# Every second low part of the weights on VectorE from the first weight on

### What does this kernel compute?

```python
mod = (silu(c) @ w_ada + b_ada)                  # six vectors of shift, scale, gate
x = x + g1 * hybrid_mixer(rms_norm(x) * (1 + sc1) + sh1, w_in, w_out, ...)
x = x + g2 * conv_glu_ffn(rms_norm(x) * (1 + sc2) + sh2, w_ffn_up, ..., w_ffn_down)
mod, mod_c = silu(c_2) @ w_mod + b_mod, silu(c_ctx) @ w_mod + b_mod
x = x + ga * token_mixer(..., w_in_2, w_a_up, w_b_up, w_o)
x = x + gm * (square(relu(modulate(x) @ w_ff1)) @ w_ff2)
```

### What was edited?

The flag that lets VectorE make the even parts' low parts is true from the start, and no longer set ahead of the MLP. `_make` then alternates from the first weight on: the first half of each loaded block goes to VectorE, the second to POOL. Nothing else differs: the list of steps, its order, the loads, the slots and the semaphores stay, and PE waits for VectorE's count of low parts where the part is even.

```diff
@@ -252,7 +252,7 @@
         self.raw_free = [[] for _ in range(RAW_SLOTS)]
         self.free = [self.never for _ in range(SPLIT_SLOTS)]
         self.block = None
-        self.vector_shares = False
+        self.vector_shares = True
 
     def add(self, view, groups, k_blocks, width=NW):
         for g in groups:
@@ -1447,7 +1447,6 @@
         m.r_pos = T("mlp_pos", [P, TT, NW])
         need("mlp")
         normed_activation(x_res, 5, "mlp", act_a, y[:, 0, :], [x_done])
-        W.vector_shares = True
         rows_free = [x_done]
         pos_free = [x_done]
 
```

### Where does the old version spend its time?

One profiled execution on the slowest core, in us unless ns is written; L12 is line 12 of the kernel. 1 busy time (PEld: TensorE's weight loads), 2 busy tenths in 40 slices (PEclk: granted clock), 3 DMA queues, 4 the chain that ended last, 5 costly groups with the idle time before them and its releaser, 6 DMA issues.

```text
span 3485.3 us, 33690 instructions
## 1 busy us (share of the span) xinstructions
PE 2971.7 (85%) x13180; PEld 2378.7 (68%) x13180; DVE 1934.0 (55%) x1931; ACT 1350.4 (39%) x1675; POOL 2083.3 (60%) x812
## 2 busy tenths in 40 slices
PE   0487968977499888988988998778999899999998
PEld 0465847756377767767766786556777688888886
DVE  6455447434555596997868334667453453333334
ACT  0333233333244433433355443444434443444442
POOL 0474324266399887988877996444888544444443
PEclk9998979978699998999999999889999899999999
DMA  8575344366577665665665876554676575555553
GB/s 334 216 273 177 126 145 146 113 241 247 190 253 253 212 217 194 220 216 201 227 217 191 280 272 217 173 184 167 250 270 235 187 271 178 185 181 181 184 197 138
DMA packets 165565, 728.08 MB, mean 209 GB/s; under 512 B 17544, under 2 KB 48976, under 8 KB 104096
## 3 DMA queue, kind: packets, MB, share of 16 engines
q1 hardware_dynamic: 77344, 512.60, 40.6%
q10 hardware_dynamic: 87072, 212.11, 18.6%
q0 software_dynamic: 992, 1.23, 0.2%
HBM read 704.40 MB, written 21.47 MB: 208 GB/s over the span
## 4 chain that ended last, share of the span: by engine, by line
PE 58%; DVE 21%; DMA 7%; POOL 6%; ACT 3%; issue 3%; ACTq 2%; SPq 0%; DVEq 0%; POOLq 0%
PE psum L1646 17%; PE psum L1647 16%; PE psum L1648 16%; DVE mod_acc L2283 10%; POOL w_lo L1582 5%; PE psum L1638 2%; DMA raw<-w_ada 2%; PE psum L1657 2%; ACTq L2041 1%; DMA mod_raw<-w_mod 1%; DVE da_qk L2274 1%; PE psum L1745 1%; DMA mod_raw<-w_ada 1%; DVE first_mod_acc L2283 1%; DVE ff_y L2274 1%
## 5 line engine op out<-in xcount | busy, mean ns | idle before, releaser
L1582 POOL TENSOR_TENSOR w_lo<-raw,w_hi 128x1024 fp32r<-128x1024 f32 (+1 forms) x754 | 2034.1, 2718 | 1149.9 <-ACT w_hi L1976 1149.1
L1976 ACT ACTIVATE w_hi<-raw 128x1024 fp32r<-128x1024 f32 (+1 forms) x880 | 924.9, 1057 | 1123.4 <-PE psum L1648 952.5
L2283 DVE SCALAR_TENSOR_TENSOR mod_acc<-mod_raw,vec_cols,mod_acc 128x1024 f32<-128x1024 f32 x360 | 833.0, 2327 | 356.3 <-DMA mod_raw<-w_mod 187.2
L1646 PE MATMUL psum<-w_hi,act_a_hi 128*128 128x512 f32 (+1 forms) x2016 | 838.9, 416 | 60.8 <-POOL w_lo L1582 45.6
L1647 PE MATMUL psum<-w_lo,act_a_hi 128*128 128x512 f32 (+1 forms) x2016 | 813.4, 403 | 0.0
L1648 PE MATMUL psum<-w_hi,act_a_lo 128*128 128x512 f32 (+1 forms) x2016 | 813.0, 403 | 0.0
L1646 PEld LDWEIGHTS psum<-w_hi,act_a_hi 128*128 128x128 f32 x2016 | 391.5, 194 | 167.4 <-POOL w_lo L1582 62.2
L1648 PEld LDWEIGHTS psum<-w_hi,act_a_lo 128*128 128x128 f32 x2016 | 389.6, 193 | 94.6
L1647 PEld LDWEIGHTS psum<-w_lo,act_a_hi 128*128 128x128 f32 x2016 | 392.1, 194 | 85.8
L2274 DVE TENSOR_TENSOR w_lo<-raw,w_hi 128x1024 fp32r<-128x1024 f32 x126 | 156.5, 1242 | 368.3 <-ACT w_hi L1976 366.0
L1646 PE MATMUL psum<-w_hi,act_b_hi 128*128 128x512 f32 x640 | 266.5, 416 | 9.3 <-POOL w_lo L1582 9.2
(11 more groups left out here) (402 smaller groups left out, 2842.7 us busy)
## 6 DMA issues: line engine op xcount, KB each, us to landing
raw<-w_ff SPq DMA_DIRECT2D x128, 1024.0 KB, 4.8
mod_raw<-w_mod ACTq DMA_DIRECT2D x192, 512.0 KB, 3.9
raw<-w_ffn_up SPq DMA_DIRECT2D x88, 1024.0 KB, 4.8
raw<-w_in SPq DMA_DIRECT2D x80, 1024.0 KB, 5.7
mod_raw<-w_ada ACTq DMA_DIRECT2D x128, 512.0 KB, 4.4
raw<-w_ffn_down SPq DMA_DIRECT2D x44, 1024.0 KB, 5.8
raw<-w_ada SPq DMA_DIRECT2D x32, 1024.0 KB, 5.9
raw<-w_in_moba SPq DMA_DIRECT2D x24, 1024.0 KB, 6.2
```

The source lines that it names most:

```text
L1582: e.tensor_tensor(lo, src, hi.bitcast(F32), ALU.subtract).then_inc(s.w_lo_p, 1)
L1646: e.matmul(out, act.hi[:, k0 + k, rows], hi[:, k, :], start=first and k == 0, stop=False)
L1976: e.activation(hi, src, ACT.Copy).then_inc(s.w_hi, 1)
L2283: return e.scalar_tensor_tensor(out=out, in0=a, scalar=by, in1=b, op0=op0, op1=op1)
```

### What were the times without the change?

| | |
|---|---|
| median of three runs | 3490.42 us (3479.31 to 3493.38) |
| the profiled execution | 3487.12 us |
| its span, first to last instruction | 3485.3 us |
| mean granted clock of TensorE | 0.935 of full speed |
| low parts on POOL / on VectorE | 754 / 126 |

### Did it help?

Faster: a run takes 0.64% less time than it did.

The changed kernel takes 3464.1 us in the median of 8 runs (3457.17 to 3469.86) against 3483.56 for the kernel before in the same session: a ratio of 0.9936, with a 95% interval of 0.9919 to 0.9952. It is faster by 0.64%, some 19 us between the medians, where the steps of the forecast summed to 43.

The account below looks back on a forecast made before the run. No engine was taken as full; VectorE and POOL hold each other up from 1204 to 1740 us. 3487.1 - 48 - 15 + 20 = 3444, or 3447 beside the median, with a range of 3385 to 3525.

Parts of the forecast that it names:

- the three cases: Whole kernel: faster 0.63, same 0.21, slower 0.16, with about 0.5% (17 us) needed to tell a change.
- A: Feed-forward stretch with two modulation vectors, 1204 to 1740: fewer VectorE and POOL turns, -48 us, between -81 and -11.
- C: Recurrence and attention, 246 to 747 and 2140 to 2445: moved parts burden VectorE, +20 us, near ends -19 and +79.
- Both countings: Stretch 1204 to 1740: by turns, 47 us less; by VectorE's busy time, 457 us falling to 446.
- B: Elsewhere, where PE waits for POOL's low parts: shorter waits, -15 us, between nothing and 30 us less.
- D: Last MLP, stretch 952 to 1204, loads and stores: no change, put at nothing.
- become the bound: Rival, stretch 1204 to 1740: moved parts shut out at 3.30 us each, total 3558 or 3561; slower's chance 0.16.
- the 2.4 that decides: Stretch 1204 to 1740: VectorE becomes the bound when its mean low part passes 2.4 us.
- The given-back case: Rival: recurrence and attention cost +79, cancelling gains elsewhere, 3503 or 3506, no change; given back or hidden, chance 0.21.
- Its last sum, 3486: Same no-change verdict if VectorE's idle time stays in stretch 1204 to 1740 (-11) and PE's waits elsewhere gain nothing.
- The ceiling: Rival: stretch 1204 to 1740 reaches PE's pace, -81, other PE waits -30, total 3376 or 3379; chance 0.15.

Follow-up runs that it names:

- e3: Changed kernel, but VectorE makes every low part in the feed-forward part and POOL none there: 3425.1 us, 0.9818 of the kernel before.
- e6: Changed kernel, but VectorE's part of each split stands one weight part later in the list everywhere: 3432.7 us, 0.9862 of the kernel before.
- e7: Changed kernel, but feed-forward modulation rows skip the first 512 columns of each second-matrix product, made up beside the rest: 3457.3 us, 0.9934 of the kernel before.
- e7b: Changed kernel with all feed-forward low parts on VectorE and no modulation rows beside the first 512 columns of second-matrix products: 0.9827 of the kernel before.
- e2: Changed kernel, but low parts are shared everywhere except in the feed-forward part: 3491.2 us, 1.0001 of the kernel before.
- e1: Changed kernel, but low parts are shared only in the feed-forward part and the last MLP: 3472.4 us, 0.9955 of the kernel before.
- e9: Changed kernel, but outside the feed-forward part VectorE's part of a split stands one weight part later: 3418.6 us, 0.9804 of the kernel before.
- e11: Changed kernel, but VectorE's part of each split stands half a weight part later everywhere: 3430.5 us, 0.9852 of the kernel before.
- e5: Changed kernel, but all 880 low parts are on VectorE and none on POOL: 3385.8 us, 0.9725 of the kernel before.

### Why was the prediction right, and where it was not?

Faster by over 0.5%, the likeliest of the three cases, is what the median shows (0.64%, its interval from 0.48 to 0.81%). The time, 3464 for 3447, lies within the range; the gain is about half of the forecast. That it is no smaller is in part luck: A missed by 21 us, and C, which missed by 16 the other way, made up for most of it.

**A was mis-sized: -48 forecast, -27 measured.** Both countings of the step described VectorE. Its busy time came out even lower than they said (419 us for 446), and rows at 1.82 us were better than the 2.2 expected; a moved part took 1.52 us. The step that failed is what follows: that VectorE's idle time, 79 us, would stay between wholly and not at all, and that the 59 us of eviction waits would mostly go. VectorE's idle time grew to 92 us (511.2 - 418.7): the waits for column sums fell from 35 to 11, and 54 us in front of roundings came new. PE's wait for evictions fell by 18 us only. A mean load does not say when an eviction comes up in a queue kept in order; PE's busy time plus its waits gives the stretch to 0.1 us for before, changed, e3, e6, e7 and e7b alike (e7b's 457.3 + 18.2 + 1.2 is its 476.7), but this sum only says where the time lies, not what a wait will be. e3 shows that the turns were worth the whole step, -50, but only when all of POOL's low parts leave, not half. Behind the stretch, the rest of the feed-forward part took 5 us more (119.4 to 124.3 between the same products), which no term foresaw.

**B had the right sign and half the size: -15 forecast, about -7.** PE's waits for low parts went from 60.4 us on POOL to 42.3 on POOL and 10.7 on VectorE.

**C came out at +4 for +20, by two errors that nearly cancel.** Between the same products the two stretches take 501.4 + 306.2 = 807.6 us before and 499.9 + 311.9 = 811.8 after. The first difference is within the spread; the 6 us of the second come again in e2, e3 and e7 (311.6 to 313.3) and not in e1 (306.0). The wait for the rounding was put near nothing; e9, which changes only the place of the low part there, gives its price:

```profile
249.80:738.10 488.30, 399.63 (x2123) 329.34 (x2121) 267.06 (x413) 152.51 (x241) 90.85 (x38) 0.89 0.47 158
2100.90:2390.90 290.00, 239.29 (x1049) 181.80 (x1048) 222.45 (x467) 140.09 (x206) 72.30 (x29) 0.91 0.55 185
```

That is 778.3 us, 33 less than changed (in all stages outside the feed-forward part less the start, 2440.1 us changed and 2391.6 in e9, it is 48; by the ratios 46). And the freed time was put at 19 us. Without its moved low parts VectorE is busy 267.6 - 49.1 = 218.5 us in the first stretch and 221.0 - 39.1 = 181.9 in the second, against 255.2 and 216.8: 72 us freed, nearly four times as much, as query products fell from 2.46 to 1.44 us and many small forms got shorter too. With the place mended, e9's 778.3 are 29 below the 807.6 of before: so far the freed time brings 29 and the place takes 33. The first stretch's part of it, 12 of the 33 us, is not much more than the 9 us over which the same code spreads there, but e6 and e11 show it too (485.2 and 487.7 us). My reason for the low price, that what stands behind the part waits for the same products, holds for part of it: in the second projections 143 us of new waits cost about 22.

**D held.** The last MLP took 752.9 us for 752.2, the stretch from 952 to 1204 250 for 252. The forecast had no term for the context's products in front of the second projections, which took 5 us more (118.3 to 123.6 between the same products; 119.7 in e1), nor for the start, `w_out`, branches and `w_o`, whose changes (4 to 5 us each) are about as large as the spread.

**The rivals.** VectorE did not become the bound: the moved part at 1.52 us stayed far below the 2.4 that decides, and e5 shows the opposite, less time with more on VectorE. The given-back case named the right place: PE's waits for attention weights went from 54.3 to 58.9 us, and context and second projections took 9 us more. It was wrong in how much stood against it. Its last sum, 3486, is not what its terms give: with A at -11, B at nothing and C at +20 it is 3496, or 3499 beside the median, the same verdict. The ceiling's -81 in A was reached by no run; e7b came to -62 (538.6 to 476.7) with all low parts moved.

**The rule on the shared access.** Before, after and e3 bear it out as a cost of turns: the 120 rows take 3.00, 1.82 and 1.28 us in the mean as POOL makes 150, 76 and no low parts beside them. The Trainium skill (SBUF — State Buffer, "Who interferes with whom") says that who issues first gets the shared access for the whole instruction and the other blocks. The moved low parts agree in part: the longest took 3.43 us, but the median is 1.22, so most did not come second.

### What carries over to other kernels?

When two engines shut each other out, halving the work of one takes away only part of the loss (27 of 50 us in the stretch here); moving all of it to the faster engine can cost that engine little, because its own instructions get back what they lost. When an instruction moves to a queue that is kept in order, price its place as well as its length: put it behind the work that is ready, except where that queue is so full that the moved result comes late. To size a gain on the engine that sets the end, add up that engine's busy time and its waits, and ask which of those waits the change really takes out.

### What did the runs show that was not expected?

A whole low part costs VectorE 1.22 us once POOL makes none, so all 880 take it 1070 us where 754 had taken POOL 2034. The granted clock of the same products rose with fewer waits, 0.93 before, 0.94 changed, 0.95 in e3 and 0.97 in e7b, and PE's busy time for about 2,020 of its matmuls fell with it from 476.8 to 457.3 us. These means lie between its two levels (1.2 and 2.4 GHz). Fewer waits did not always bring more of the upper one: e6 waits 51.5 us in its cut where before waits 61.8, and has 0.93 and 481.7 us busy. Putting VectorE's low parts off brought blocking into the last MLP, where they had none (e6's take 1.93 us there instead of 1.23), without cost: PE was busy 738.5 of 742 us.
